# Block attention: another order of the sixteen query tiles of a head

**Profiler page.** One profiled execution on the slowest core, in us unless ns is written; L12 is line 12 of the kernel. 1 busy time (PEld: TensorE's weight loads), 2 busy tenths in 40 slices (PEclk: granted clock), 3 DMA queues, 4 the chain that ended last, 5 costly groups with the idle time before them and its releaser, 6 DMA issues.

```text
span 3861.5 us, 54184 instructions; the slowest of 8 cores (3844.4 to 3861.5 us)
## 1 busy us (share of the span) xinstructions
PE 3722.6 (96%) x18672; PEld 1750.3 (45%) x18672; DVE 1593.7 (41%) x3519; ACT 1186.1 (31%) x2207; POOL 176.7 (5%) x334
## 2 busy tenths in 40 slices
PE   5999889999998999998999999999999999999999
PEld 2445444444443444444444444444444444444444
DVE  2456756455451111112335555555555553111222
ACT  4345554222341111110324444444444442000111
POOL 0100000000000000000000000000000000010000
PEclk9999989999999999999999999999999999999999
DMA  8378766233064343334752232323432334868542
GB/s 221 78 114 133 122 133 117 47 62 61 19 124 73 65 87 62 64 67 131 227 164 61 59 66 59 66 59 66 107 66 59 66 63 72 237 184 185 175 150 95
DMA packets 419177, 392.61 MB, mean 102 GB/s; under 512 B 345056, under 2 KB 365152, under 8 KB 403680
## 3 DMA queue, kind: packets, MB, share of 16 engines
q1 hardware_dynamic: 371904, 250.71, 24.3%
q0 software_dynamic: 47008, 138.43, 20.8%
HBM read 379.11 MB, written 98.04 MB: 124 GB/s over the span
## 4 chain that ended last, share of the span: by engine, by line
PE 89%; DMA 4%; DVE 2%; SPq 2%; issue 2%; ACT 1%; DVEq 0%; POOL 0%; ACTq 0%; POOLq 0%
PE ps L355 58%; PE ps L789 16%; PE ps L366 6%; PE ps L708 5%; DMA m_pt<-m_p 1%; DVE m_s L1169 1%; PE ps L518 1%; PE ps L485 1%; DMA p_xt<-x 1%; DMA wv<-w_big 1%; DMA scr_mfill<-m_k 1%; SPq L1645 0%; PE ps L692 0%; DMA m_k<-scr_mrot 0%; SPq L1730 0%
## 5 line engine op out<-in xcount | busy, mean ns | idle before, releaser
L355 PE MATMUL ps<-h2T,fring 128*128 128x512 bf16 x5632 | 1215.9, 379 | 0.0
L355 PEld LDWEIGHTS ps<-h2T,fring 128*128 128x128 bf16 x5632 | 551.0, 98 | 664.3
L355 PE MATMUL ps<-hT,wt 128*128 128x512 bf16 x3712 | 840.0, 380 | 3.6 <-DVE r_rt L1066 2.6
L789 PE MATMUL ps<-d_wd,d_gtt 128*128 128x512 bf16 x2816 | 608.1, 379 | 0.0
L355 PEld LDWEIGHTS ps<-hT,wt 128*128 128x128 bf16 x3712 | 360.5, 98 | 417.0 <-issue 9.5
L789 PEld LDWEIGHTS ps<-d_wd,d_gtt 128*128 128x128 bf16 x2816 | 275.5, 98 | 332.4 <-issue 0.4
L1372 DVE SCALAR_TENSOR_TENSOR f_yb<-f_ub,f_convw,f_yb 128x512 f32<-128x512 f32 x352 | 264.5, 752 | 341.4 <-ACT f_yb L1006 322.7
L1372 DVE SCALAR_TENSOR_TENSOR f_ya<-f_ua,f_convw,f_ya 128x512 f32<-128x512 f32 x352 | 264.5, 752 | 237.9 <-ACT f_ya L1006 219.6
L366 PE MATMUL ps<-wv,hT 128*128 128x512 bf16 x1536 | 359.1, 385 | 0.0
L1324 DVE TENSOR_TENSOR g_sg<-ps,g_sg 128x512 f32<-128x512 f32 x128 | 82.5, 686 | 495.9 <-PE ps L355 494.6
L1401 DVE TENSOR_TENSOR e_xr<-ps,e_xr 128x512 f32<-128x512 f32 x128 | 87.8, 690 | 438.2 <-PE ps L789 390.8
(11 more groups left out here) (128 smaller groups left out, 2566.0 us busy)
## 6 DMA issues: line engine op xcount, KB each, us to landing
fring<-w_upt POOLq DMA_DIRECT2D x88, 512.0 KB, 7.0
wt<-w_cols POOLq DMA_DIRECT2D x71, 512.0 KB, 7.4
e_xr<-scr_x SPq DMA_DIRECT2D x32, 1024.0 KB, 6.9
scr_gt<-f_g SPq DMA_DIRECT2D x44, 512.0 KB, 3.8
d_gtt<-scr_gt SPq DMA_DIRECT2D x32, 704.0 KB, 9.9
p_xt<-x SPq DMA_DIRECT2D x16, 1024.0 KB, 6.9
o_xb<-x SPq DMA_DIRECT2D x16, 1024.0 KB, 6.5
scr_x<-o_xb SPq DMA_DIRECT2D x16, 1024.0 KB, 5.7
```

Source lines behind the costliest of these rows:

```text
L355: mm = pe.matmul(k.ps[bank][:, :], wt[:, w0 + kc, :], acts[:, kc, j * 512:(j + 1) * 512], start=(kc == 0), stop=(kc == last))
L789: mm = pe.matmul(k.ps[n % 8][:, :], gt[:, kc * 128:(kc + 1) * 128], T[f"d_wd{w}"][:, kc, :], start=(kc == 0), stop=(kc == NH - 1))
```

**Timings so far.**

| what | us |
|---|---|
| median of three timed executions | 3960.1 |
| lowest and highest of them | 3882.24 and 4530.31 |
| the profiled execution | 3862.52 |
| its span, slowest core | 3861.5 |
| TensorE busy in the span | 3722.6 |
| VectorE, ScalarE, GpSimd busy | 1593.7, 1186.1, 176.7 |
| block attention in the profiled execution | 215 to 665 |

**Task.**

```python
bscore = jnp.einsum('hqd,hnd->hqn', qc.astype(jnp.float32), km_b)
past = jnp.arange(NB) < cb
bscore = jnp.where(past[None, None, :], bscore, -jnp.inf)
_, idx = lax.top_k(bscore, topk)
...
s_own = jnp.where((kpos[None, :] <= qpos[:, None])[None], s_own, -jnp.inf)
p = jax.nn.softmax(jnp.concatenate([s_sel, s_own], axis=-1), axis=-1).astype(dtype)
o = jnp.einsum('hqnk,hqnkd->hqd', p_sel, v_sel) + jnp.einsum('hqk,hkd->hqd', p_own, v_own)
```

**Modification.** The sixteen steps of a head take their query tiles from a list. Buffers, banks, signals, and the places of the projection pieces, stores and loads still go by the step. The block bias is waited for at the fourth step of a head, the first with a tile of 8 or more, and the last chunk of a head's last step is found from the list. The first two value products both wait for one earlier signal.

```diff
+M_TILES = [7, 6, 5, 15, 0, 14, 1, 13, 2, 12, 3, 11, 4, 10, 8, 9]
+
+
+def m_tile(g):
+
+    return M_TILES[g % NT]
...
 for _g in range(NSTEP):
-    for _c in range(chunks(_g % NT)):
+    for _c in range(chunks(m_tile(_g))):
         CHUNK_AT[_g, _c] = len(CHUNK_AT)
...
 def pe_scores(pe, k, g):
 
-    s, t = g // NT, g % NT
+    s, t = g // NT, m_tile(g)
...
-    if t == 0:
+    if g % NT == 0:
         pe.wait_ge(*k.qk_in[s % 3].at(s))
...
 def pe_values(pe, k, g):
 
-    s, t = g // NT, g % NT
+    s, t = g // NT, m_tile(g)
...
-    elif g == 1:
+    else:
         pe.wait_ge(*k.act_out.at("mv", 0, 15))
...
-                act.wait_ge(*k.psum_full.at("m_S", 16 * (REST_SLOT[key[1]] - 3) + 15, 3))
+                act.wait_ge(*k.psum_full.at("m_S", 16 * (REST_SLOT[key[1]] - 3) + 15, chunks(M_TILES[15]) - 1))
...
-        W = (t + 1) * 128
+        W = (m_tile(g) + 1) * 128
...
 def dve_step_max(dve, k, g):
...
-    s, t = g // NT, g % NT
+    s, t = g // NT, m_tile(g)
...
-    if t == 8:
+    if g % NT == 3:
         dve.wait_ge(*k.dve_out.at("m_bias", s))
...
-        sp.dma_start_transpose(out=T[f"m_pt{g % 4}"][:, 0:t + 1, :], in_=T[f"m_p{g % 2}"][:, 0:(t + 1) * 128]).then_inc(
+        n = m_tile(g) + 1
+        sp.dma_start_transpose(out=T[f"m_pt{g % 4}"][:, 0:n, :], in_=T[f"m_p{g % 2}"][:, 0:n * 128]).then_inc(
             *k.pt_in[g % 4].mark(g))
```

More of the change, by code:

```diff
@@ L869, in act_step_out @@
 def act_step_out(act, k, g):
-    s, t = g // NT, g % NT
-    if t == 0 and s >= 2:
+    s, t = g // NT, m_tile(g)
+    if g % NT == 0 and s >= 2:
         act.wait_ge(*k.om_out[s % 2].at(s - 2))
@@ L1601, in sp_head @@
         sp.wait_ge(*k.fill_out.at(3 * (h - 6) + 2))
-        sp.wait_ge(*k.psum_full.at("m_S", 16 * (s - 3) + 15, 3))
+        sp.wait_ge(*k.psum_full.at("m_S", 16 * (s - 3) + 15, chunks(M_TILES[15]) - 1))
     else:
```

**After the run.** Run time went up by 1.4%.

| kernel | executions | median, us | lowest and highest, us |
|---|---|---|---|
| before | 5 | 3882.24 | 3858.3 and 4530.31 |
| with the new order | 5 | 3916.29 | 3909.97 and 4351.98 |

The ratio is 1.0145 with a 95% interval of 1.0112 to 1.0177, so the new order is slower by 1.45%.

The account below looks back on a forecast made before the run. The prediction took TensorE as nearly saturated in block attention, waiting about 44 of 450 us. Its terms, -6 - 8 + 5 + 7 = -2 us, gave 3880 us from the lowest time of before, 3882, with a range of 3850 to 3965 us.

Parts of the forecast that it names:

- That no work changes, and that waits are what is at stake: Block attention: the same 128 steps run, no work removed; only TensorE's waits, about 44 of 450 us, can be won directly.
- 6 us fewer waits for VectorE: Block attention: alternating large and small tiles evens out VectorE's load, so 6 of TensorE's 7.8 us of VectorE waits go.
- 8 us fewer waits for transposes: Block attention: with work evened out, 8 of TensorE's 27.3 us of waits for transposed probabilities go.
- 5 us for the buffer shared by the large tiles: Large tiles share one probability buffer: exponential plus transpose, 7.1 us, overruns a 6.4 us pair; half of 10 us counted, +5.
- 7 us for the next head's keys: Shorter last steps of a head leave the next head's keys about 1.5 us less at each of five heads, +7.
- the clock: Block attention: a few microseconds of clock that TensorE's pauses cost, winnable besides the waits.
- The strongest way to the other side: Single buffer and shorter pair: 48 large steps with 1.7 us more each, +80 us, about 3962; over 2% slower: chance 0.05.

**Why the prediction was wrong.**

The main cause of the slowdown is that in the new order the transposed probabilities of the large tiles arrive with nothing in hand: the median time from the landing to the value product is 0.24 to 0.79 us for tiles 15 to 11, where it was 1.70 to 3.72. TensorE's pauses for them rose from 22.6 to 60.2 us (mean of eight cores), and block attention, the stage where the order acts, from 439.7 to 488.7 us. The largest single part is the probability buffer: all large tiles fall on steps of one parity, and each one's exponential has to wait for the transpose of the large one before. With a third buffer for the small tiles, the stage took 470.0 us, 18.7 less, and with two pairs of tiles turned about instead, 17.2 less. Both gains arise mostly at the transpose of tile 11, which the chain of waits had made late enough to meet a 512 KB weight load: in the first head it landed after 11.9 us and, with either edit, after 3.7. In the ascending order the third buffer changed the kernel's time by nothing that the interval shows. With the store of the last head's output moved away and tile 15 put one step further behind the block selection, both on top of the third buffer, the stage took 452.7 us, another 17.3 less. 13.0 us remain, mostly late transposes again (33.5 us of pauses against 22.6), and 2.9 us of waits for keys.

The forecast was no change, 3880 us, as the sum of four terms in block attention, -6 - 8 + 5 + 7 = -2 us. Measured is a kernel 1.45% slower, 3916.29 us, with 49.0 us more in block attention. That the time lies inside the stated range of 3850 to 3965 us is no merit of the sum: the range was wide for the spread between executions, and the slowdown is clear of noise and rests on a mechanism that the sum had with the wrong sign. Term by term:

- That no work changes, and that waits are what is at stake, was right: the busy times of VectorE and ScalarE per shape are the same, and everything behind block attention takes the same time.
- 6 us fewer waits for VectorE was right in sign and too large. Ahead of the scores, where a bank has to come free, TensorE's wait for VectorE fell from 7.1 to 5.2 us in the mean of eight cores, and from 7.8 to 4.7 on the slowest. (The 5.6 us that the profile of that core puts down to VectorE ahead of value products are late transposes: each of these products started 0.35 us behind its transpose's landing.)
- 8 us fewer waits for transposes was the step that failed, in sign: they rose by 37.6 us, from 22.6 to 60.2. The argument was that evenly spread work waits less. But values come three steps behind their scores. Before, the steps around a large tile were long too, and tile 15's transpose landed 1.70 us ahead of its product in the median; with every second step short it is 0.24 us. The forecast never set a large tile's own way, 3.6 + 2.2 + 4.9 = 10.7 us, against these three steps.
- 5 us for the buffer shared by the large tiles named the right mechanism and mis-sized it; without that chain the stage was 18.7 us shorter. The estimate set exponential and transpose against the length of a pair of steps, found an overrun on three pairs, and took half of it as hidden. Where nothing else was in the way it was indeed hidden: in the last head five pairs took 6.67, 7.12, 6.11, 5.92 and 5.60 us, and the head took 50.4 us against 51.3 before. What the estimate lacked is that the chain used up the time in hand. A transpose that then met a 512 KB weight load, such as one of tile 11 that landed after 12.95 us, held TensorE up for 7.8 us: at that step TensorE paused 20.1 us over all heads, against 1.9 before and 1.3 with the third buffer.
- 7 us for the next head's keys was 2.9 us, from 13.9 to 16.8 in the mean of eight cores.
- Left out were the two neighbours of tile 15: the 512 KB store right behind its transpose and the block selection right ahead of it. Both were in the program text, at fixed steps, and moving them apart made 17.3 us. Not in the sum either was the clock, which the forecast named only as a possible gain: it stood at its lower level for 20 us more of the stage.

The strongest way to the other side was named as the single buffer together with the shorter pair, leaving values waiting in every pair, at +80 us. The buffer was the largest part, but values didn't wait much in every pair (2.1 and 1.0 us over eight heads at tiles 13 and 12): the loss of 49.0 us lies in the first six heads and, within a head, mostly at steps 3 to 5 and 11, where stores, weight loads and the selection stand.

**What to carry to other kernels.**

Before steps are reordered to even out the load, read for the largest steps how long their input lies ready before it is used: 1.7 to 3.7 us in hand were what the uneven order paid for here, and the mean load per engine doesn't show them. Read a wait together with the program's own conditions: a pause that the profile puts down to another engine's signal can be a late transfer. Buffers that alternate by step number see only every second step, so a strict large-small order turns two buffers into one for the large steps; turn pairs about or give the small ones a buffer of their own. What is tied to a fixed step number (stores, loads, a selection) gets new neighbours in every reordering and has to be placed again.

**What was not expected of the hardware.**

A transpose of one 128x128 tile landed 2.3 us after its issue in the median when only transposes were in flight, and one of 16 tiles after 4.4 us (the kernel before, 64 and 57 cases), so sixteen times the data took less than twice the time. Other traffic costs more than size does. A transpose of 12 tiles in the new order landed after 3.8 us in the median with no other transfer in flight (24 cases), and after 7.7 us, 5.6 to 14.0, beside a 512 KB weight load and two 128 KB stores (31 cases). The single tile behind the 512 KB store took 3.4 to 6.0 us without a weight load in flight and 8.3 us in the median with one; being small did not spare it.

ScalarE's idle time says little by itself: with a third buffer in the ascending order its wait for transposes fell from 74.5 to 18.9 us, and the kernel's time stayed within the interval.
